# Early quarter scores of eight heads in one PSUM bank, once per 128-token block

**Profiler page.** One profiled execution on the slowest core, in us unless ns is written; L12 is line 12 of the kernel. 1 busy time (PEld: TensorE's weight loads), 2 busy tenths in 40 slices (PEclk: granted clock), 3 DMA queues, 4 the chain that ended last, 5 costly groups with the idle time before them and its releaser, 6 DMA issues.

```text
span 3407.5 us, 58396 instructions; the slowest of 8 cores (3379.9 to 3407.5 us)
## 1 busy us (share of the span) xinstructions
PE 3191.8 (94%) x19070; PEld 1606.0 (47%) x19070; DVE 2098.7 (62%) x3966; ACT 1633.4 (48%) x3986; POOL 1449.8 (43%) x1658
## 2 busy tenths in 40 slices
PE   5789898899999999999999999999999999999777
PEld 2434444444454544444454545444444445454556
DVE  4736657376675747485766657484847576574655
ACT  4414446164553536373544455463625364654463
POOL 4433425345352535354453515353534435252423
PEclk9899999999999999999999999999999999999888
DMA  8898768986778577767444343444444443445665
GB/s 157 203 191 171 153 143 166 190 171 173 167 211 204 167 188 173 193 189 205 154 173 167 115 164 124 147 180 144 155 164 146 143 155 124 155 155 212 227 229 198
DMA packets 90770, 583.38 MB, mean 171 GB/s; under 512 B 9456, under 2 KB 20080, under 8 KB 25328
## 3 DMA queue, kind: packets, MB, share of 16 engines
q1 hardware_dynamic: 71472, 439.13, 36.2%
q0 software_dynamic: 19008, 140.52, 24.8%
HBM read 637.28 MB, written 78.64 MB: 210 GB/s over the span
## 4 chain that ended last, share of the span: by engine, by line
PE 53%; DVE 11%; DMA 11%; ACT 11%; POOL 7%; issue 7%; SPq 0%; POOLq 0%; DVEq 0%; ACTq 0%
PE pb L377 41%; DMA sb_wb<-wall 9%; PE pb L384 8%; POOL sb_xa L991 2%; DVE sb_st L900 1%; POOL sb_kd L1045 1%; DVE sb_S L883 1%; ACT sb_h L605 1%; ACT sb_fr L651 1%; ACT sb_ktl L658 1%; DVE sb_fr L823 1%; DMA sb_wb<-wsc 1%; DVE sb_vtok L907 1%; DMA wsc<-sb_wb 1%; ACT sb_fr L653 1%
## 5 line engine op out<-in xcount | busy, mean ns | idle before, releaser
L377 PE MATMUL pb<-sb_h,sb_wb 128*128 128x512 bf16 (+1 forms) x6912 | 1526.7, 372 | 104.1 <-DMA sb_wb<-wall 40.1
L377 PEld LDWEIGHTS pb<-sb_h,sb_wb 128*128 128x128 bf16 x6912 | 670.1, 99 | 827.0 <-issue 164.8
L384 PE MATMUL pb<-sb_wb,sb_h 128*128 128x512 bf16 x3264 | 767.8, 383 | 36.3 <-DMA sb_wb<-wall 28.4
L950 DVE SCALAR_TENSOR_TENSOR sb_fr<-sb_fr,pb 128x512 f32<-128x512 f32 (+1 forms) x288 | 189.7, 659 | 657.8 <-PE pb L377 657.8
L731 ACT ACTIVATE sb_fr<-pb 128x512 f32<-128x512 f32 (+1 forms) x288 | 165.1, 573 | 715.3 <-PE pb L377 597.3
L384 PEld LDWEIGHTS pb<-sb_wb,sb_h 128*128 128x128 bf16 x3264 | 313.1, 99 | 386.1 <-issue 55.2
L1064 POOL TENSOR_TENSOR sb_fr<-sb_fr 128x512 f32<-128x512 f32 (+1 forms) x144 | 174.1, 1209 | 548.2 <-DVE sb_fr L826 548.2
L377 PE MATMUL pb<-sb_gu,sb_wb 128*128 128x512 bf16 (+1 forms) x1152 | 259.4, 368 | 0.0
L377 PE MATMUL pb<-sb_kdT,sb_wb 128*128 128x512 bf16 (+1 forms) x1152 | 258.9, 368 | 0.0
L377 PE MATMUL pb<-sb_vtok,sb_wb 128*128 128x512 bf16 (+1 forms) x1152 | 240.9, 367 | 2.0 <-DVE sb_vtok L952 0.6
L1116 POOL TENSOR_TENSOR sb_fr<-sb_fr,sb_gu 128x512 f32<-128x512 f32 (+1 forms) x144 | 159.3, 1106 | 194.9 <-ACT sb_fr L712 194.8
(11 more groups left out here) (146 smaller groups left out, 4672.5 us busy)
## 6 DMA issues: line engine op xcount, KB each, us to landing
sb_wb<-wsc SPq DMA_DIRECT2D x314, 1024.0 KB, 5.3
sb_wb<-wall POOLq DMA_DIRECT2D x126, 1024.0 KB, 12.9
wsc<-sb_wb SPq DMA_DIRECT2D x48, 1024.0 KB, 7.9
yp<-sb_x SPq DMA_DIRECT2D x8, 2048.0 KB, 7.2
sb_x<-xp SPq DMA_DIRECT2D x7, 2048.0 KB, 12.7
sb_Bsp<-bspd SPq DMA_DIRECT2D x17, 512.0 KB, 6.7
sb_x<-xp POOLq DMA_DIRECT2D x1, 2048.0 KB, 11.7
sb_x<-spw POOLq DMA_DIRECT2D x1, 2048.0 KB, 22.8
```

The lines of the kernel that those rows point to most:

```text
L377: ins = e.matmul(p_[:, :T], lhsT=w_[:, kc, j * 128:(j + 1) * 128], rhs=src[:, kc, :T], start=kc == 0, stop=kc == 7)
L384: ins = e.matmul(p_[:, :], lhsT=h_[:, kc, tb * 128:(tb + 1) * 128], rhs=w_[:, kc, :], start=kc == 0, stop=kc == 7)
L950: e.scalar_tensor_tensor(out=gate[k % 4][:, :T], in0=gate[k % 4][:, :T], scalar=1.0, in1=pbank[where[("pm", u, k)]][:, :T], op0=ALU.add, o ...
```

**Old kernel.**

| what | value |
|---|---|
| median of 3 runs | 3403.95 us (3399.49 to 3408.19) |
| the profiled execution, time | 3409.06 us |
| its span, slowest core (core 7) | 3407.5 us |
| PE busy (matmul) | 3191.8 us, 94% |
| DVE busy | 2098.7 us, 62% |
| ACT busy | 1633.4 us, 48% |
| POOL busy | 1449.8 us, 43% |
| granted TensorE clock, mean of core 7 | 0.98 |

**Reference program.**

```python
def hgrn2_recurrence(q, k, i, log_f, s0):
    def step(S, blk):
        qc, kc, ic, fc = blk                     # (B,H,L,d)
        b = jnp.cumsum(fc, axis=2)               # cumulative log-forget within block
        b_last = b[:, :, -1:, :]
        o_inter = jnp.einsum('bhtk,bhkv->bhtv', qc * jnp.exp(b), S)
        rel = jnp.where(mask, b[:, :, :, None, :] - b[:, :, None, :, :], -jnp.inf)
        a = jnp.einsum('bhtk,bhsk,bhtsk->bhts', qc, kc, jnp.exp(rel))
        o_intra = jnp.einsum('bhts,bhsv->bhtv', a, ic)
        S_new = jnp.exp(b_last[:, :, 0, :])[..., None] * S + jnp.einsum('bhsk,bhsv->bhkv', kc * jnp.exp(b_last - b), ic)
        return S_new, o_inter + o_intra

def trunk_layer(x, c, s0, lb, ...):
    h = rms_norm(x, norm_g) * (1 + scale) + shift
    u, v, z_a, q, f, i, z_b, g_a, g_b = jnp.split(h @ w_in, edges, axis=-1)
    y_a = gmlp_spatial(gelu(u), layer_norm(gelu(v)), w_s, b_s) * silu(z_a)
    o, s_new = hgrn2_recurrence(silu(q), k, i, log_f, s0)
    y_b = rms_norm(o) * silu(z_b)
    m = sigmoid(g_a) * (y_a @ w_pa) + sigmoid(g_b) * (y_b @ w_pb)
    return x + gate * (m @ w_o), s_new, v
```

**Change tried.** The early quarters of all eight heads of a block are made in one go at the block's first step (`hf == 0`), ahead of that step's 128x128 scores, in one bank that both steps of the block read. The bank is free once the masking of the block's second step is through. At block 0 the wait is now for the keys and queries of all eight heads at once. The number of matmuls is as before, and so are the copies on VectorE.

```diff
+                def early(b):
+                    pe_ = bank(("Ae", u, b), t_at, t_at.at(u, 8 * b + 8))
+                    e2 = 160 if q["p"] else 64
+                    if b == 0:
+                        tk = t_q2 if q["p"] else t_qx
+                        e.wait_ge(tk.sem, tk.at(u, 8))
+                        e.wait_ge(t_ek.sem, t_ek.at(u, 8))
+                    for h in range(8):
+                        c = h * 32
+                        k_, q_ = ktl[:, h, b * 128:(b + 1) * 128], qx[:, h, b, :]
+                        e.matmul(pe_[0:32, c:c + 32], lhsT=k_[:, 0:32], rhs=q_[:, 0:32], start=True, stop=True)
+                        ins = e.matmul(pe_[64:96, c:c + 32], lhsT=k_[:, 64:96], rhs=q_[:, e2:e2 + 32], start=True, stop=True, tile_position=(0, 64))
+                    closes(("Ae", u, b), ins)
+
                 def scores_and_update(k):
                     b, hf = k // 2, k % 2
                     pa = bank(("A", u, k), t_at, t_at.at(u, 4 * k + 2))
-                    pe_ = bank(("Ae", u, k), t_at, t_at.at(u, 4 * k + 4))
+                    if hf == 0:
+                        early(b)
...
-                    if b == 0:
-                        tk = t_q2 if q["p"] else t_qx
-                        e.wait_ge(tk.sem, tk.at(u, 4 * hf + 4))
-                        e.wait_ge(t_ek.sem, t_ek.at(u, 4 * hf + 4))
...
                     closes(("A", u, k), ins)
-                    e2 = 160 if q["p"] else 64
-                    for i in range(4):
-                        c = i * 32
-                        e.matmul(pe_[0:32, c:c + 32], lhsT=ks[i][:, 0:32], rhs=qs[i][:, 0:32], start=True, stop=True)
-                        ins = e.matmul(pe_[64:96, c:c + 32], lhsT=ks[i][:, 64:96], rhs=qs[i][:, e2:e2 + 32], start=True, stop=True, tile_position=(0, 64))
-                    closes(("Ae", u, k), ins)
...
                 def masked(k):
-                    pe_ = pbank[where[("Ae", u, k)]][:, 0:128].rearrange("p (i x) -> p i x", x=32)
+                    pe_ = pbank[where[("Ae", u, k // 2)]][:, k % 2 * 128:k % 2 * 128 + 128].rearrange("p (i x) -> p i x", x=32)
...
-                    e.copy_predicated(out=at[0:32, :, 0:32], mask=mask(0, 32, 128, 160), data=pe_[0:32, :, :])._wait_ge(full, nfull[("Ae", u, k)]).then_inc(t_at.sem, 1)
+                    e.copy_predicated(out=at[0:32, :, 0:32], mask=mask(0, 32, 128, 160), data=pe_[0:32, :, :])._wait_ge(full, nfull[("Ae", u, k // 2)]).then_inc(t_at.sem, 1)
```

**Effect.** The kernel now needs 3.2% more time.

The kernel after the change took 3.2% longer: the ratio of its runs to those of the kernel before is 1.0317, with a 95% interval of 1.0292 to 1.0342. On 3404 us that is 108 us more, about 3512 us.

A forecast was written before the change was run, and what follows sets the result against it. The prediction took TensorE, busy 94% of the span, to bound the kernel. To 3404 us it added 71 for stalls in prompt and sample units and took off 11 for waits for weights: 3464 us, range 3436 to 3488.

The forecast's parts named there:

- the mechanism: First dense group behind a block's second step must wait for that same step's masking; before, for an update a step old.
- The stalls behind steps 5 and 7: Prompt units, dense groups after blocks 2 and 3: masking not covered by update and outputs, estimated 1.1 us each.
- the stall behind step 3: Prompt units, dense groups after block 1's second step: waiting for the last masking copy, 2.0 us.
- 4.2: Microseconds lost per prompt unit behind steps 3, 5 and 7: 2.0 + 1.1 + 1.1; 67 us for 16 units.
- Block 0, which was to stall nothing: First block of a prompt unit: one opening fewer lies between, a whole dense group more covers the wait, no stall.
- The sample units: The two sample units: a loss of perhaps 4 us together.
- The 11 us that the forecast took back: Dense groups: part of 40.1 us of waits for weights from memory absorbs the loss; 11 us taken off.
- The moved matmuls: Early-quarter matmuls on TensorE: none removed, moved by a few tenths of a microsecond, four fewer banks opened per prompt unit.

**Why the prediction was wrong.**

Forecast were 3464 us, with a range of 3436 to 3488; about 3512 us came out. The direction and the mechanism were right; the forecast added time, 60 us, was little over half of the 108 measured.

**The main cause.** Two steps now take 11 banks instead of 12 from the rotation of eight, so the bank of the early quarters goes to the first dense group behind a block's second step, and that group must wait until this very step's masking is through. On the profiled core TensorE waited 122.2 us in 57 waits for the last masking copy, 100.8 us of it before dense groups, against none before. With one bank set apart for the early quarters, and everything else of the change kept, the kernel took 0.9988 of the time before (0.9951 to 1.0024) and those waits were gone. With nothing but the dense groups' wait for the masking put into the prompt units of the old kernel it took 1.027 (1.019 to 1.035), where the whole change made 1.0317.

**The stalls behind steps 5 and 7: this is where the forecast failed.** The dense groups in question follow the second steps of blocks 1, 2 and 3, which are steps 3, 5 and 7 of a unit. The forecast gave the stall behind step 3 2.0 us, held that VectorE would have caught up after it, and so gave steps 5 and 7 1.1 us each, the part of the masking alone that TensorE doesn't cover. In units 3 to 15 of all eight cores the three stalls were 1.99, 2.24 and 1.93 us in the mean. VectorE was on time only at the steps between: it began the masking of steps 4 and 6 within 0.04 us of the end of the scores, that of step 5 1.27 us late and that of step 7 0.94 to 1.11 us late, in every one of these units. One unit of the kernel after, core 5, the timeline of VectorE and the TensorE rows between:

```profile
983.53 0.40 PE L458 MATMUL pb<-sb_qx,sb_ktl 128*128 128x128 bf16 x4
...
983.97 0.55 DVE L875 CAST_PREDICATED sb_ATs<-sb_maskA,pb 64x384 bf16<-64x384 uint32 x1 [1.19 <-PE pb L458]
...
985.50 1.12 DVE L889 SCALAR_TENSOR_TENSOR sb_S<-sb_S,sb_fac,pb 128x128 f32<-128x128 f32 x4
...
986.54 0.69 DVE L906 BATCH_NORM_STATS2 sb_st<-sb_fr 128x6 f32<-128x512 f32 x1
...
987.15 0.80 DVE L913 TENSOR_SCALAR sb_vtok<-sb_fr,sb_mv,sb_rsv 128x1024 bf16<-128x1024 f32 x1
...
987.86 0.69 DVE L906 BATCH_NORM_STATS2 sb_st<-sb_fr 128x6 f32<-128x512 f32 x1
987.89 0.39 PE L458 MATMUL pb<-sb_qx,sb_ktl 128*128 128x128 bf16 x4
...
988.94 0.69 DVE L894 TENSOR_TENSOR sb_szb<-pb,sb_xn 128x512 bf16<-128x512 f32 x1 [0.15 <-POOL sb_xn L1118]
...
989.55 0.54 DVE L875 CAST_PREDICATED sb_ATs<-sb_maskA,pb 64x384 bf16<-64x384 uint32 x1
...
990.75 0.29 DVE L878 CAST_PREDICATED sb_ATs<-sb_maskA,pb 32x128 bf16<-32x128 uint32 x1
...
991.19 1.89 PE L384 MATMUL pb<-sb_wb,sb_h 128*128 128x512 bf16 x8 [2.24 <-DVE sb_ATs L878]
```

At step 4 VectorE stood idle for 1.19 us until the scores came: caught up. But between that masking and the next it has the state update, the statistics and normalisation of v and a head gate to do, 5.58 us from masking to masking, while TensorE comes back with new scores after 4.36 us. One step later VectorE is 1.3 us late again. So the three stalls made 6.16 us a unit in the mean instead of 4.2. When the head gate was moved from ahead of the masking to behind it, VectorE was on time at steps 3 and 7 (0.05 and 0.04 us in the mean) and the stalls behind them were 1.02 us, near the 1.1 that the forecast had for a VectorE on time; so the estimate of the masking itself was sound, and what was wrong was that VectorE would be on time. A busy share of 62% hid how little time VectorE has left in these steps.

**The clock was left out of the sum.** A group of 16 dense matmuls behind such a stall took 5.30 us in some units and 3.61 in others. The granted clock by stretches on core 5, the first of them within a stall of 2.21 us behind step 3 (the columns are length, busy time of PE, PEld, DVE, ACT and POOL, the clock as a share of 2.4 GHz, DMA share, GB/s):

```profile
976.00:978.00 2.00, 0.00 (x0) 0.03 (x1) 1.88 (x6) 1.09 (x8) 1.32 (x3) 1.00 0.86 262
978.00:980.00 2.00, 2.00 (x8) 0.81 (x9) 2.00 (x6) 0.00 (x0) 1.50 (x2) 0.76 1.01 279
980.00:983.30 3.30, 3.30 (x15) 1.16 (x15) 1.79 (x4) 1.76 (x5) 0.80 (x2) 0.63 0.73 308
983.50:988.00 4.50, 4.50 (x43) 2.57 (x35) 3.91 (x11) 3.21 (x14) 1.85 (x3) 1.00 0.05 16
```

TensorE did nothing for 2 us at full clock, and shortly after it took up work the clock went to its lower level, 1.2 GHz, for a part of the next 5.3 us: the means of 0.76 and 0.63 are mixtures of the two levels. In units 3 to 15 this happened 13 times on a core in the mean, and not once before the change; it cost 22.1 us there. The old kernel with the wait for the masking alone lost 23.7 us in this way, and the one with a bank set apart nothing, so it follows from the stall. The Trainium skill ("TensorE: Matmul & The Clock Gate", "A second HAM failure mode: psum-queue depth-cycling") tells of a kernel whose TensorE stands idle for short times between matmul groups while it cycles through PSUM banks, and whose clock keeps switching between its two levels. The trace agrees: the clock fell and rose again those 13 times.

**Block 0, which was to stall nothing.** Units 3 to 15 of the eight cores are 104, and in 58 of them that is so. In the other 46, all of them units whose block 0 shares VectorE with a finished tile's final norm, the second dense group behind the block's second step waited 0.55 to 1.16 us: 0.4 us a unit in the mean.

**The sample units, "perhaps 4 us" in the forecast: 11.1.** There the bank falls to a state update of the last step, and the masking it waits for stands behind a head gate that waits for GpSimd: on the profiled core one such update waited 7.39 us, the one of the other sample unit 6.61.

**The 11 us that the forecast took back, as waits for weights that a later TensorE would be spared: about 3.** In the mean of eight cores all of TensorE's waits for weights fell from 81.3 to 78.3 us, nearly all of it in the first three units. What the stalls took the place of was another wait: that for the head gate, 7.3 us before the change in units 3 to 15, 4.1 in the first three and 11.3 in the sample units, of which 0.5 are left in the steps. The part of the kernel outside the steps gave nothing back (1.3 us more).

**The moved matmuls** were worth 0.2 us in every pair of steps: where nothing stalls, the scores of step 4 follow those of step 2 after 9.10 us instead of 9.30.

Added up for units 3 to 15, in the mean of the cores: stalls behind the masking +85.3 (80.1 behind steps 3, 5 and 7, where 4.2 a unit had made 55, and 5.1 in block 0), waits for the head gate and for weights -8.1, lower clock +22.1, and 10.5 us less for the rest, 88.8 in all.

**What to carry to other kernels.**

In a rotation of shared buffers the number of times that a round takes a buffer is part of the schedule: taking one out moves every later group onto another one's buffer. So list who inherits from whom before and after, and price the new pair by when the old reader ends. Where such a wait is for a second engine, compare its work per round of the loop with the bounding engine's round. Here a stall let VectorE catch up for the next step and no longer, as its 5.58 us of work stood against a round of 4.36. A buffer whose readers are late may be better set apart: here that brought the time back to that of the kernel before (0.9988 of it).

**What the runs showed of the hardware.**

Stalls of about 2 us were enough to bring TensorE to its lower clock, and whether they did differed between units with the same stall. In units 3 to 15 of the kernel after, on eight cores, none of the 135 groups of 16 matmuls behind a stall of 1.73 to 1.98 us was slowed, and 47 of the 73 behind one of 2.06 to 2.22 us were (5.30 us instead of 3.61 in most). Of the 104 groups of 8 behind a stall of 2.24 us 57 were, up to 3.50 us instead of 1.89. With the wait for the masking alone in the old kernel, 34 groups behind stalls of 1.77 to 2.00 us were slowed too.

VectorE's normalisation of v (128x1024, f32 to bf16) took 0.83 us in the mean of 64 in the kernel after, and 1.03 with the head gate moved, where one that began 0.15 us behind a GpSimd operation took 1.44. In the kernel after, a GpSimd operation that began 0.2 us behind it took 1.49 us instead of 1.04. The Trainium skill ("SBUF — State Buffer", "Who interferes with whom") states that a VectorE instruction in a mode that uses both port pairs contends with GpSimd for the pair that they share, that whichever issues first holds it, and that the other is fully blocked. The trace agrees in who was lengthened, but not in how much: the GpSimd operation still had 0.89 us to run by the profile, and the normalisation took 0.64 us longer. No run here shows which mode the instruction was in.
